# Output products inside attention as three products of split halves

### What is the reference?

```
def trunk_layer(x, past, lw, lam_init, t5_table):
    ...
    hn = rmsnorm(x, g_mix)
    parts = split_proj(jnp.einsum('btd,dn->btn', hn, w_in))
    ...
    out = lax.map(run, tuple(blk(a) for a in qs) + (pos_q.reshape(nb, Q_BLOCK),))
    ...
    x = x + jnp.einsum('btm,md->btd', mixed.astype(x.dtype), w_out)
```

### Which lines change?

The two f32 matmuls of a piece become six matmuls of a rounded type (fp32r): for each of two chunks of 128, high weights by high mix, high by low, low by high. ScalarE writes the high half by a copy and VectorE the low half by a subtraction, for the weights and the mix of a group, three to four turns ahead of its products. The halves lie in the rows of `mix` of groups that are not yet written, and in the slot of output weights of fx, whose fetch moves to the end of the attention stage. The windows of the products start two turns later.

```diff
+    m.mix_split = {g: split(f"mix_split_{g}", r0 + i * TOK, 2 * TOK)[0] for g, i in MIX.items()}
+    m.w_out_split = [split(f"w_out_split{i}", w_out0 + i * 2 * D_MODEL, 2 * D_MODEL)[0] for i in range(2)]
...
-FILLED = dict(ds=(21, 45), df=(60, 84))
+FILLED = dict(ds=(23, 45), df=(62, 84))
...
+def split_views(m, g):
+
+    if g == "ds":
+        w_high, x_high = m.mix_split["fx"][:, 0:2 * D_MODEL], m.mix_split["sb"][:, :]
+    else:
+        w_high, x_high = m.w_out_split[0][:, :], m.mix_split["ds"][:, :]
+    return (w_high, m.w_out_split[W_OUT_SLOT[g]][:, :]), (x_high, m.mix_split[g][:, :])
+
+
+def split_product(nc, m, g, n, out):
+
+    c, p = divmod(n, 3)
+    w, x = split_views(m, g)
+    w = [v.rearrange("p (k n) -> p k n", k=2) for v in w]
+    x = [v.rearrange("p (k n) -> p k n", k=2) for v in x]
+    terms = [(k, i, j) for k in range(2) for i, j in ((0, 0), (0, 1), (1, 0))]
+    for q, (k, i, j) in enumerate(terms):
+        ins = nc.tensor.matmul(out[:, 0:PIECE], w[i][:, k, c * P:(c + 1) * P], x[j][:, k, p * PIECE:(p + 1) * PIECE],
+                               start=q == 0, stop=q == len(terms) - 1)
+    return ins
...
-                if e == 21:
-                    wait_copied(sp, plan.of["product", ("ds", 3 * KC - 1), 0][0])
-                    load_w_out(m, a, l, "fx")(sp, s.w_out_in0)
...
             wait_copied(sp, plan.of["product", ("df", 3 * KC - 1), 0][0])
+            load_w_out(m, a, l, "fx")(sp, s.w_out_in0)
             load_w_out(m, a, l, "sb")(sp, s.w_out_in1)
...
                     if n == 0:
                         pe.wait_ge(w_out_in[W_OUT_SLOT[g]], 16)
-                        if g == "ds":
-                            pe.wait_ge(s.ended_dve, len(BLOCKS))
-                        else:
-                            pe.wait_ge(s.finished, len(BLOCKS))
+                        pe.wait_ge(s.w_low, 1 + (g == "df"))
+                        pe.wait_ge(s.mix_low, 1 + (g == "df"))
                     bank_free(t)
-                    product_piece(nc, m, [g], n, PT(t.i)).then_inc(s.turned, 1)
+                    split_product(nc, m, g, n, PT(t.i)).then_inc(s.turned, 1)
...
+            def split_high(v):
+
+                for k, (g, (first, _)) in enumerate(FILLED.items()):
+                    w, x = split_views(m, g)
+                    if v == first - 4:
+                        act.wait_ge(w_out_in[W_OUT_SLOT[g]], 16)
+                        if g == "ds":
+                            act.wait_ge(s.scored, maps_before("df"))
+                        else:
+                            act.wait_ge(s.turned, plan.of["product", ("ds", 3 * KC - 1), 0][0].i + 1)
+                        nc.scalar.copy(w[0], m.w_out_flat[W_OUT_SLOT[g]]).then_inc(s.w_high, 1)
+                    if v == first - 3:
+                        if g == "ds":
+                            act.wait_ge(s.ended_dve, len(BLOCKS))
+                        else:
+                            act.wait_ge(s.finished, len(BLOCKS))
+                        nc.scalar.copy(x[0], m.mix_flat[:, MIX[g] * TOK:(MIX[g] + 2) * TOK]).then_inc(s.mix_high, 1)
...
+            def split_low(v):
+
+                for k, (g, (first, _)) in enumerate(FILLED.items()):
+                    w, x = split_views(m, g)
+                    if v == first - 3:
+                        dve.wait_ge(s.w_high, k + 1)
+                        nc.vector.tensor_tensor(w[1], m.w_out_flat[W_OUT_SLOT[g]], w[0].bitcast(F32), ALU.subtract).then_inc(s.w_low, 1)
+                    if v == first - 2:
+                        dve.wait_ge(s.mix_high, k + 1)
+                        nc.vector.tensor_tensor(x[1], m.mix_flat[:, MIX[g] * TOK:(MIX[g] + 2) * TOK], x[0].bitcast(F32), ALU.subtract).then_inc(s.mix_low, 1)
```

More of the change, by code:

```diff
@@ L215, in place @@
     m.w_out = [at(e + i * 2 * D_MODEL, 2, D_MODEL)[0] for i in range(2)]
+    m.w_out_flat = [at(e + i * 2 * D_MODEL, 2 * D_MODEL)[0] for i in range(2)]
+    w_out0 = e
     more, e = at(e + 4 * D_MODEL, 2, STRIP)
@@ L1318, in stage_attend @@
              "turned", "kept_act", "kept_dve", "summed", "recips_done", "ended_dve", "ended_act", "squared", "rstd_ready",
-             "finished", "dve_steps", "act_steps"]
+             "finished", "dve_steps", "act_steps", "w_high", "w_low", "mix_high", "mix_low"]
     group_loads = dict(ds=0, df=80, fx=80, sb=64)
@@ L1672, in _ @@
                 keep_sticks(plan.ended_at(v - 2, "sb"))
+                split_high(v)
         @block.vector
@@ L1781, in _ @@
                 normalise(plan.ended_at(v - 2, "ds", "df", "fx"))
+                split_low(v)
 def load_gate_up(m, a, l, j):
```

### What did one profiled run look like?

One profiled execution on the slowest core, in us unless ns is written; L12 is line 12 of the kernel. 1 busy time (PEld: TensorE's weight loads), 2 busy tenths in 40 slices (PEclk: granted clock), 3 DMA queues, 4 the chain that ended last, 5 costly groups with the idle time before them and its releaser, 6 DMA issues. The chain is left out here.

```text
span 3612.8 us, 58689 instructions
## 1 busy us (share of the span) xinstructions
PE 3354.2 (93%) x21837; PEld 2922.9 (81%) x21837; DVE 2388.4 (66%) x5038; ACT 1131.4 (31%) x2355; POOL 188.6 (5%) x264
## 2 busy tenths in 40 slices
PE   8988999899879999999898999998996999999995
PEld 6877876566579999999788788655664999999994
DVE  4889975757455665666568899566575566656656
ACT  4322235556321211112132322455463212111112
POOL 1212100000000000000022111000000000000000
PEclk9998999989989999999999999998998999999997
DMA  2221251010011111111012222411000111111101
GB/s 96 80 77 60 80 188 56 27 52 22 12 53 47 52 35 52 45 42 41 20 50 83 81 79 86 154 64 32 28 29 29 46 42 52 35 52 51 36 30 49
DMA packets 227920, 202.92 MB, mean 56 GB/s; under 512 B 25207, under 2 KB 213143, under 8 KB 226439
## 3 DMA queue, kind: packets, MB, share of 16 engines
q1 hardware_dynamic: 227718, 200.27, 17.5%
HBM read 155.15 MB, written 40.72 MB: 54 GB/s over the span
## 5 line engine op out<-in xcount | busy, mean ns | idle before, releaser
L1823 PE MATMUL psum<-h_split,gate_up_split 128*128 128x352 f32 x6336 | 1021.3, 322 | 43.8 <-DVE gate_up_split L1937 43.8
L1823 PEld LDWEIGHTS psum<-h_split,gate_up_split 128*128 128x128 f32 x6336 | 1013.3, 188 | 47.9 <-issue 46.3
L1967 DVE TENSOR_TENSOR arena<-arena,psum 128x352 f32<-128x352 f32 x1056 | 513.7, 521 | 316.3 <-PE psum L1823 316.3
L1823 PE MATMUL psum<-hid_split,down_split 128*128 128x352 f32 x3168 | 523.6, 325 | 11.1 <-DVE down_split L1937 11.1
L1823 PEld LDWEIGHTS psum<-hid_split,down_split 128*128 128x128 f32 x3168 | 517.2, 190 | 11.6 <-issue 11.6
L862 PE MATMUL psum<-w_in_split,h_split 128*128 128x256 f32 x3456 | 418.9, 281 | 1.5 <-ACT arena L993 1.5
L862 PEld LDWEIGHTS psum<-w_in_split,h_split 128*128 128x128 f32 x3456 | 405.9, 190 | 9.4 <-issue 7.4
L1134 DVE TENSOR_SCALAR_CACHE_REDUCE flags<-arena,selection 128x512 uint8<-128x512 f32 (+5 forms) x384 | 363.4, 946 | 13.7
L1694 DVE CUSTOM_DVE_ANT_0 arena<-psum,arena 128x128 f32<-128x128 f32 (+8 forms) x288 | 198.1, 704 | 167.5 <-PE psum L1462 52.9
L1908 ACT CAST hid_split<-hidden 128x1056 fp32r<-128x1056 f32 x44 | 47.4, 1076 | 832.1 <-DVE hidden L1952 832.1
L864 PEld LDWEIGHTS psum<-h_split,w_in_split 128*128 128x128 f32 x1728 | 281.5, 191 | 9.6 <-issue 9.4
(11 more groups left out here) (174 smaller groups left out, 3037.6 us busy)
## 6 DMA issues: line engine op xcount, KB each, us to landing
w_in_raw<-in_w_in SPq DMA_DIRECT2D x24, 1024.0 KB, 5.3
gate_up_raw<-in_w_gate SPq DMA_DIRECT2D x44, 512.0 KB, 3.8
gate_up_raw<-in_w_up SPq DMA_DIRECT2D x44, 512.0 KB, 4.8
down_raw<-in_w_down SPq DMA_DIRECT2D x44, 512.0 KB, 3.2
arena<-k_turned SPq DMA_DIRECT2D x8, 1184.0 KB, 5.6
k_turned<-arena SPq DMA_DIRECT2D x72, 128.0 KB, 2.1
q_turned<-arena SPq DMA_DIRECT2D x48, 176.0 KB, 1.9
arena<-bias_row SPq DMA_DIRECT2D x4, 2048.0 KB, 11.6
```

The lines of the kernel that those rows point to most:

```text
L1823: ins = nc.tensor.matmul(out, w[i], x[k], start=(first and n == 0), stop=(last and n == 2))
L1967: nc.vector.tensor_tensor(x, x, bank(m, down_bank[p])[:, 0:PIECE], ALU.add).then_inc(s.added, 1)
```

### What were the times without the change?

| what | value |
|---|---|
| time, median of 3 runs (lowest to highest) | 3615.29 us (3609.85 to 3615.82) |
| profiled execution, its time | 3614.62 us |
| its span | 3612.8 us |
| PE busy | 3354.2 us, 93% |
| PE weight loads busy | 2922.9 us, 81% |
| VectorE busy | 2388.4 us, 66% |
| ScalarE busy | 1131.4 us, 31% |

### Did it help?

The edit hardly moved the run time (-0.28%).

The changed kernel takes 3605.6 us (median of 13 runs, 3600.2 to 3608.3) against 3615.2 us before (13 runs). The ratio is 0.9972 with a 95% interval of 0.9964 to 0.9981, so the change makes it faster by 0.28%, some 10 us.

A forecast was written before the change was run, and what follows sets the result against it. The matrix engine was taken to set the pace where the output products run. From 3615 us, about 23 saved on the pieces and 13 added by the splits gave near 3605; predicted 3604 us, range 3590 to 3616.

The forecast's parts named there:

- the matrix engine sets the pace where the products run: In the output-product windows, PE is busy 19.2 to 19.5 and 18.2 of 20 us, so PE time saved shortens the kernel.
- the 60%: Share of the PE saving counted for the pieces outside the later window; nearly all was counted for that window's 48.
- The saving of 0.30 us a piece: Each of 96 output-product pieces holds PE 0.96 us instead of about 1.26, 29 us before discounting.
- term for the split piece: Six matmuls on split halves at 0.16 us each, from the feed-forward stage, hold PE for 0.96 us a piece.
- The term for the f32 piece: Two f32 matmuls, four records with gaps of 0.31 us, hold PE for about 1.26 us a piece.
- the two copies and two subtractions cost 3 to 4 us at each of four places: Splits at a group's start, about 2.1 us a copy and 2.3 a subtraction, delay the kernel 13 us in all.
- the later weight fetch is free: The later output-weight fetches have ten long units left and cost nothing.
- The forecast's way to the other side: Short units lack slack: 9 us of split work lands four times, 36 us against 23 saved, 3628 us; slower given 0.12.

### Why was the prediction right, and which step of it was off?

The kernel was forecast at 3604 us, in a range of 3590 to 3616, and takes 3605.6, against 3615.2 before. The cause: six short matmuls hold TensorE 0.22 us less a piece than the two f32 matmuls did, 96 x 0.22 = 21 us, and the splits that they need give about 10 us back. With everything of the change but the short matmuls (f32 matmuls on the high halves) the kernel took 3624.4 us, 19 us more than the changed kernel (21 by the ratios to the kernel before), and with only the later windows and fetch it took 3616.5 us. Below, a unit is one step of the attention loop, and its time is the distance from its first score on VectorE to that of the next.

- That the matrix engine sets the pace where the products run, so that its time is the kernel's: right, and more fully than forecast. The prediction counted nearly all of the saving in the later window (forgetting and stick-breaking units) and 60% of it in the differential group's. Almost every unit with one piece in it is 0.22 us shorter in both, although TensorE was idle for 1.8 of 20 us in the latter. So the 60% was too low.
- The saving of 0.30 us a piece: the step that was off. Its term for the split piece, 6 x 0.16 = 0.96 us, is right (a second piece adds 0.97 us to a unit). The term for the f32 piece, 4 x 0.31 = 1.26 us, was too large: a second f32 piece adds 1.18 us. The 0.31 was an average of three gaps, the first of which holds the start of the piece: four records of one piece begin at 609.4, 609.8, 610.1 and 610.4 us, so the inner gaps are 0.3 and the first 0.4. The changed piece has such a start too. A start was counted on one side only. The too large saving and the too small share in the first window cancel, which is luck: 23 us forecast, 21 measured.
- Why a split piece is shorter is argued from its times and not shown by a run of its own; the number of passes fits. The Trainium skill, FP8 and Floating Point Precision, section TensorE Precision Notes, says that a true FP32 matmul goes through the array in four passes. By that the f32 piece has eight passes, and the split one an estimated six, one for each of its matmuls. The trace shows four records for the first and six for the second, so it doesn't show passes themselves, but its times agree: 1.18/8 = 0.148 us and 0.97/6 = 0.16 us a pass. The gain is 18% of a piece and not the quarter that the passes alone would give.
- That the two copies and two subtractions cost 3 to 4 us at each of four places, 13 us in all: near in sum, wrong in its spread. Their durations were 2.29 and 2.33 us on VectorE, as forecast, and 1.90 and 1.96 us on ScalarE, for 2.1. Between the kernel with f32 products on split halves and the one with the later windows and fetch alone, the sparse group's splits cost 5.5 us in one layer and 2.9 in the other and the differential group's 1.4 us each, 11.2 us together in the attention stages (7 to 8 us by the times of the whole kernels, with some 6 us of uncertainty). In the four units where they stand the sparse group's splits cost 2.4 to 2.5 us in either layer, below the 3 to 4 of the forecast, and ScalarE's copies are the larger part of it: with the subtractions left out, 1.8 of 2.5 us stayed.
- What the prediction didn't have in the cost of the splits: TensorE's clock. The sparse group's splits stand among units in which it is at 1.2 GHz. TensorE idles there for 2.17 us in one go while VectorE subtracts, and in the changed kernel the lower level lasts two units longer than before: the second of these took 5.2 us instead of 2.7. Where the clock came back earlier, in the second layer of the kernel with f32 products on the halves, the same unit took 3.4 us. Of the 5.5 us 2.5 lie in that unit, of the 2.9 us 0.1. That the splits hold the clock down is likely, but not shown: with the sparse group's splits left out the same unit took 3.3 us in one layer and still 4.9 in the other. The Trainium skill, TensorE: Matmul & The Clock Gate, section What's actually happening, says that the half-rate clock is the default, that activity lifts it, and that the point of transition varies from run to run. The runs here agree: one kernel, profiled twice, had the same unit at 5.54 and at 3.33 us.
- That the later weight fetch is free: right. With the later windows and fetch alone the ratio was 1.0009 (0.9998 to 1.0019).
- The forecast's way to the other side, that all 9 us of ScalarE and VectorE work land on the path each time (3628 us), didn't come. The loop catches up: after the two long units (4.66 and 3.93 us against 2.33 and 1.68 with the later windows and fetch alone) the next takes 1.59 us against 3.45.

What stays open: with the subtractions left out the kernel took 3592 us in one set of runs and 3597 in another, 8 to 13 us less than the changed kernel, of which the first trace shows 4.7 us in the attention stages. Its two profiles, 3597.3 and 3577.5 us, differ by the clock: about half of it at the first six units of the forgetting group, where it was low in the profile of the kernel before and in both of the changed one, and stayed up in both layers of the faster profile; without the sparse group's splits (3586.2 us) it stayed up there in one layer. Why it then stays up was not found. So no share of the 10 us can be given to the subtractions by the times alone.

### What carries over to other kernels?

Where TensorE's stream is the limit, split products in a rounded type bought 18% of an f32 product of 352 columns here, and the whole gain depends on how many matmuls use one split: 24 pieces saved 5.3 us a group and the splits took 1.4 to 5.5 us back. Try such one-time work where units are long and the clock is up, not among the shortest units: the splits cost 1.4 us in the one place, and 2.9 and 5.5 us in the other, where TensorE idled for 2 us. No run moved them, so that this would help is an inference. And take the time by which an operation holds an engine from a place that has one more of it than its twin (1.18 us here), as start and drain then cancel; the busy time of one alone (1.45 us) has them in.

### What did the runs show of the hardware that was not expected?

- The same instructions at the same places took 3577.5 us in one run and 3597.3 in another. Nearly all of the 23 us by which the attention stages of the two differ (other stages give 3 us back) lies in some nine units of each layer in which the granted clock was 1.00 in one run and about half in the other; the units 55 to 60 of one layer took 13.9 and 20.8 us. A median of four or five runs is not enough to size a change of 10 us in such a kernel. Distances unit by unit size it better, if units at another clock are kept apart.
- Away from those places the distance between units with the same work in them repeats within 0.03 us over all six kernels, so a change of 0.22 us in one piece can be read from a single trace.
